# Mean squares of the dilated heads moved from VectorE to ScalarE in a two-layer decoder trunk

### Which function is being tuned?

```python
def mixer_layer(x, cos, sin, g_norm, w_in, q_norm_sb, k_norm_sb, q_norm_dil, k_norm_dil, ...):
    h = rmsnorm(x, g_norm) @ w_in
    qa, ka, va, qb, kb, vb = jnp.split(h, ...)          # six blocks of 512 columns
    o_sb = stick_breaking(rmsnorm(heads(qa), q_norm_sb), rmsnorm(heads(ka), k_norm_sb), heads(va))
    qb = apply_rope(rmsnorm(heads(qb), q_norm_dil), cos, sin)
    kb = apply_rope(rmsnorm(heads(kb), k_norm_dil), cos, sin)
    o_dil = dilated_attention(qb, kb, heads(vb))
    o = jnp.concatenate([rmsnorm(o_sb, g_out_sb), rmsnorm(o_dil, g_out_dil)], axis=-1)
    return x + o @ w_out
```

### What was edited?

For blocks n = 2 and 3 of each layer, DVE's `head_squares` is gone. ACT does that work behind taking the block out of PSUM, at i = 24 and 32: eight Squares of 128 x 128, one for each token tile and head, each with its sum taken by the accumulator (`accum_out`); then Ln of sum/128 + EPS, in one instruction with scale and bias, and Exp. EPS comes from a new column `EPS_C`, which POOL sets at the start. The old Ln and Exp of these blocks at i = 25 and 33 are gone. The counts of `ms_done` change accordingly (`MEANS`).

```diff
-ROOTS = 6
+ROOTS, MEANS = 6, 4
-A_ROOT = {9: 0, 17: 1, 25: 2, 33: 3}
+A_ROOT, A_SQ_ROOT = {9: 0, 17: 1}, {24: 2, 32: 3}
-V_SQ = {8: 0, 16: 1, 24: 2, 32: 3}
+V_SQ = {8: 0, 16: 1}
+        EPS_C = sb("epsilon", [P, 1])
             link(pool.memset(ONES[:, :], 1.0))
+            link(pool.memset(EPS_C[:, :], EPS))
                     if i in A_ROOT:
-                        roots(HSSR[:, 8 * A_ROOT[i]:8 * A_ROOT[i] + 8], r0 + A_ROOT[i])
+                        roots(HSSR[:, 8 * A_ROOT[i]:8 * A_ROOT[i] + 8], MEANS * layer + A_ROOT[i])
+                    if i in A_SQ_ROOT:
+
+                        n = A_SQ_ROOT[i]
+                        act.wait_ge(gu_free, m["gu"] + (n + 1) * TILES)
+                        for t in range(TILES):
+                            for h in range(HEADS):
+                                o, j = IN_ORDER[n] * NB + h * DH, HEADS * t + h
+                                ins = act.activation(SQ[:, t, h * DH:(h + 1) * DH], QKV[:, t, o:o + DH], ACT.Square,
+                                                     accum_out=HSS[:, 8 * n + j:8 * n + j + 1])
+                        link(ins)
+                        link(act.activation(HSSR[:, 8 * n:8 * n + 8], HSS[:, 8 * n:8 * n + 8], ACT.Ln, scale=1.0 / DH,
+                                            bias=EPS_C[:, 0:1]))
+                        act.activation(HSSR[:, 8 * n:8 * n + 8], HSSR[:, 8 * n:8 * n + 8], ACT.Exp, scale=-0.5).then_inc(root_done, 1)
```

More of the change, by code:

```diff
@@ L1208, in mixer @@
                     if i == A_ROOT_SB:
-                        roots(O_RSTD[:, 0:TILES], r0 + 4)
+                        roots(O_RSTD[:, 0:TILES], MEANS * layer + 2)
                     if i == A_O_DIL:
@@ L1226, in mixer @@
                     if i == A_ROOT_DIL:
-                        roots(O_RSTD[:, TILES:2 * TILES], r0 + 5)
+                        roots(O_RSTD[:, TILES:2 * TILES], MEANS * layer + 3)
                     if i in A_SQ_X:
```

### Where does the old version spend its time?

How to read it: one execution, slowest core, us unless ns; L and a number is a source line. 1 busy time by engine, 2 the same in 40 slices (tenths; PEclk the granted TensorE clock), 3 DMA queues, 4 the chain that set the end, 5 groups by cost and what they waited for, 6 DMA issues and landing times.

```text
span 1938.1 us, 27170 instructions
## 1 busy us (share of the span) xinstructions
PE 1913.7 (99%) x9176; PEld 1598.7 (82%) x9176; DVE 1348.5 (70%) x1580; ACT 1164.6 (60%) x1496; POOL 140.9 (7%) x152
## 2 busy tenths in 40 slices
PE   9999999999999999999999999999999999999998
PEld 7788888888887888888887888888888888888887
DVE  8686654554444455454657777898989888898996
ACT  7556543443433443444545567787878878787885
POOL 8300000000000000000200000010001100000101
PEclk9999999999999999999999999999999999999999
DMA  9555666566666666666665567999999999999997
GB/s 354 172 156 151 181 187 188 192 190 190 186 195 186 188 187 192 194 186 185 186 188 154 157 218 290 385 389 380 397 377 400 377 396 378 399 376 396 378 395 253
DMA packets 141588, 510.31 MB, mean 263 GB/s; under 512 B 15936, under 2 KB 15952, under 8 KB 140080
## 3 DMA queue, kind: packets, MB, share of 16 engines
q1 hardware_dynamic: 134288, 486.64, 72.2%
q0 software_dynamic: 7200, 22.39, 4.5%
HBM read 495.33 MB, written 13.64 MB: 263 GB/s over the span
## 4 chain that ended last, share of the span: by engine, by line
PE 90%; DVE 3%; POOL 2%; DMA 2%; ACT 2%; issue 1%; POOLq 0%; DVEq 0%; SPq 0%; ACTq 0%
PE main L598 28%; PE main L600 28%; PE main L599 28%; DMA raw_pieces<-in_ffn_moe 2%; DVE w_low L1377 1%; PE transpose L934 1%; ACT w_high L1035 1%; PE transpose L974 1%; PE transpose L616 1%; PE transpose L797 0%; PE transpose L917 0%; PE transpose L638 0%; DVE heads_scratch L1417 0%; DVE small L1418 0%; DMA heads_scratch<-in_positions 0%
## 5 line engine op out<-in xcount | busy, mean ns | idle before, releaser
L1377 DVE TENSOR_TENSOR w_low<-raw_pieces,w_high 128x1024 fp32r<-128x1024 f32 x919 | 1095.1, 1224 | 435.3 <-ACT w_high L1035 429.8
L1035 ACT ACTIVATE w_high<-raw_pieces 128x1024 fp32r<-128x1024 f32 x919 | 950.8, 1059 | 263.3 <-DMA raw_pieces<-in_ffn_dense 125.6
L598 PE MATMUL main<-w_high,xT_high 128*128 128x512 f32 (+1 forms) x1920 | 731.9, 381 | 2.9 <-DVE x_resid L1564 1.6
L600 PE MATMUL main<-w_high,xT_low 128*128 128x512 f32 (+1 forms) x1920 | 722.1, 376 | 0.0
L599 PE MATMUL main<-w_low,xT_high 128*128 128x512 f32 (+1 forms) x1920 | 721.2, 376 | 0.0
L598 PEld LDWEIGHTS main<-w_high,xT_high 128*128 128x128 f32 x1920 | 362.1, 189 | 66.5 <-issue 4.3
L600 PEld LDWEIGHTS main<-w_high,xT_low 128*128 128x128 f32 x1920 | 361.9, 188 | 66.4
L599 PEld LDWEIGHTS main<-w_low,xT_high 128*128 128x128 f32 x1920 | 362.4, 189 | 62.9
L598 PE MATMUL main<-w_high,hT_high 128*128 128x512 f32 x832 | 329.1, 396 | 0.0
L600 PE MATMUL main<-w_high,hT_low 128*128 128x512 f32 x832 | 324.6, 390 | 0.0
L599 PE MATMUL main<-w_low,hT_high 128*128 128x512 f32 x832 | 324.1, 390 | 0.0
(11 more groups left out here) (231 smaller groups left out, 818.8 us busy)
## 6 DMA issues: line engine op xcount, KB each, us to landing
raw_pieces<-in_ffn_moe SPq DMA_DIRECT2D x528, 512.0 KB, 6.3
raw_pieces<-in_ffn_dense SPq DMA_DIRECT2D x264, 512.0 KB, 3.7
raw_pieces<-in_w_in SPq DMA_DIRECT2D x96, 512.0 KB, 3.7
raw_pieces<-in_w_out SPq DMA_DIRECT2D x32, 512.0 KB, 3.6
x_resid<-in_x SPq DMA_DIRECT2D x4, 512.0 KB, 14.7
out_x<-x_resid POOLq DMA_DIRECT2D x4, 512.0 KB, 3.9
xn_rows<-token_major POOLq DMA_DIRECT2D x2, 1024.0 KB, 5.5
token_major<-in_x_t SPq DMA_DIRECT2D x1, 1024.0 KB, 9.6
```

The lines of the kernel that those rows point to most:

```text
L598: pe.matmul(out_ap, lh[ls], rh[rs], start=first, stop=False)
L600: return pe.matmul(out_ap, ll[ls], rh[rs], start=False, stop=last)
L1035: act.activation(WH[:, piece % RING, :], RAWS[:, piece % RING, :], ACT.Copy).then_inc(high_done, 1)
L1377: dve.tensor_tensor(WL[:, piece % RING, :], RAWS[:, piece % RING, :], WH[:, piece % RING, :], ALU.subtract).then_inc(low_done, 1)
```

### How fast was the old version?

| | us |
|---|---|
| median of 3 runs | 1940.07 |
| lowest and highest run | 1939.2, 1940.21 |
| the profiled execution | 1940.25 |
| its span, first to last instruction | 1938.1 |
| PE, DVE, ACT, POOL busy | 1913.7, 1348.5, 1164.6, 140.9 |
| mean granted clock of PE | 0.997 |

### What did the forecast say?

PE, busy 99%, was taken to bound the kernel, with suffix-sum waits set by DVE's queue. 5.6 us of longer waits plus 0.2 us for POOL's memset gave 5.8 us, so 1945.9 us, range 1943.2 to 1950.8.

### Faster or slower?

The edit hardly moved the run time (+0.38%).

| | us |
|---|---|
| kernel before, median of 6 runs | 1939.63 (1938.15 to 1941.02) |
| changed kernel, median of 6 runs | 1947.22 (1943.64 to 1949.24) |
| ratio | 1.0038, 95% interval 1.0027 to 1.0048 |
| profiled execution, its span | 1946.07, 1944.3 |

The change makes the kernel slower by 7.6 us, 0.38%. The forecast was 5.8 us, with a range that holds the result.

What follows compares the result with a forecast made beforehand.

Steps and rivals of the forecast that it cites:

- What bounds the kernel: PE is busy 99%; its four suffix-sum waits, 4.3 us in all, are set by DVE's own queue.
- The gain depends on ACT's chain alone: DVE loses 2.59 us four times, but its `low` waits for ACT's `high`, now behind Squares, Ln and Exp.
- The price of a Square, 0.29 us, and the 1.40 us a place: On ACT, a Square with its reading takes 0.29 us; PE's suffix sums start 1.40 us later, four times: 5.6 us.
- A: Cheap Squares on ACT: readings cost no slot, 0.20 us a Square; 2.9 us slower, 1943.0; chance 0.10.
- B: Costly Squares on ACT: each waits for the reading before it, 0.44 us; 10.4 + 0.2 us, 1950.7; chance 0.08.
- The estimate from the Trainium skill: ACTIVATE costs alone: 1.6 us for the eight Squares and about 2.7 us for the whole change.
- POOL's memset: The new memset ahead of POOL's opening chain delays PE's 3.9 us wait once: 0.2 us, at worst 0.3.
- What follows on ACT costs nothing more: ACT's later `high` of piece 31, 3.05 us late, has 14 us of cover; nothing downstream adds cost.
- The clock: Behind the suffix sums, around 90 and 120 us, the clock stays at 1.00.
- Rival C: Clock falls at PE's suffix-sum waits: all four, 11.2 us more, 1957.1; the two longer ones, 1951.5; chance 0.06.
- The warning that the prediction cites: Idle gaps between bursts of matmuls bring PE's lower clock; the 3.9 us wait agrees, the short ones do not reach it.
- Rival D: With ACT's chain short enough, DVE's relief closes all four PE waits: 4.28 us less, 1936.0; chance 0.04.

Runs made afterwards that it cites:

- squares_twice: The changed kernel with each of the eight Squares done twice, the second into scratch that nothing reads; 1963.05 us, ratio 1.0127 to the kernel before.
- both_engines: The changed kernel, in which DVE also does its old squares, sums and means of blocks 2 and 3 into unread scratch; 1947.30 us, ratio 1.0046.
- behind_high: The changed kernel with Squares, Ln and Exp one place later in ACT's queue, behind the high half of the next piece; 1934.69 us, ratio 0.9981.
- terms_first: The changed kernel with DVE making the suffix-sum operands of steps 25 and 33 ahead of those steps' low half; 1935.97 us, ratio 0.9986.
- pe_filled_less: The changed kernel with PE running 9 and 11 discarded identity matmuls while it waits for suffix-sum operands; 1944.03 us, ratio 1.0029.
- dve_behind: The kernel before, with DVE's squares of blocks 2 and 3 behind `log_terms` and ACT's roots one step later; 1943.35 us, ratio 1.0025.
- angles_first: The kernel of behind_high, with POOL making the position angles ahead of the masks; 1937.65 us, ratio 0.9995 to the kernel before.

### Why was the prediction right, and where it was not?

- *What bounds the kernel.* PE's waits at the suffix sums, set by DVE's queue: right. squares_twice turned 9.3 us of added chain work into 8.7 us of waits.
- *The gain depends on ACT's chain alone.* Right for the operands' time: both_engines left the waits at 10.2 us, and behind_high gave 3.7 us of the 4.28 that were on offer.
- *The price of a Square, 0.29 us, and the 1.40 us a place.* Right: 0.29, and 1.41 and 1.42 us. Rivals A (0.20) and B (0.44) are out. The estimate from the Trainium skill (ScalarE: Activation LUTs, What ACT_TABLE_LOAD costs), 2.7 us in all, counted the ACTIVATEs alone; the slots of the readings, 8 x 0.09 us in each of four places, make up the difference to 5.6 us. Its 186 + 0.833 x 128 = 293 ns for the ACTIVATE agrees with the 294 ns at the median here; the 0.09 us slot of the reading came from the row.
- *POOL's memset.* The operation behind it comes at 1.92 instead of 1.76 us, 0.16, as taken. But the chain that it leads varies far more by itself: PE's wait at its end, expected near 4.1 us, was 1.2 and 4.0 us in two executions of the same kernel. The term of 0.2 us is neither confirmed nor refuted.
- *What follows on ACT costs nothing more.* Right for the changed kernel: no wait of PE behind the four names ACT's later work. Once those four are gone, a little of it shows, the 1.2 and 1.2 us of terms_first against 0.5 and 0.5.
- *The clock.* This is the step that failed: the clock was to stay at 1.00 around 90 and 120 us, and it fell at both places in the first trace. Rival C failed as I had put it, all four or the longer two at 2.8 us each, but it was no rival: it comes on top. The missing term is a part of C, about half of the waits at 1.3 us. pe_filled_less has the sum without it, 5.4 us; the changed kernel stood at 7.6 and 7.8. The range held the result all the same, since it left room above the forecast for dearer Squares; they did not come, and that the clock's part fell into that room is luck. I had weighed C as a case of its own at 0.06 and left it out of the sum, though rows showed no fall at a wait of 0.85 us, a fall at 3.9, and nothing between. Where a change grows a wait into a gap that no row covers, part of the cost of a fall belongs in the sum. The warning that the prediction cites (the Trainium skill, TensorE: Matmul & The Clock Gate, section Why this matters for your kernels) concerns idle gaps between bursts of matmuls. The prediction took the short waits to be out of its reach; that held for 0.85 and 1.29 us and not for 2.26 to 2.78 us, and there the measurement decides.
- *Rival D.* A gain was to be had, but by the order and not by cheaper Squares: the wins lie in behind_high and terms_first, which break the link between ACT's chain and `log_terms` that the change had lengthened.

### What carries over to other kernels?

Moving work off a crowded engine gives nothing if the receiving engine puts it ahead of something that the crowded engine waits for; look for the item that the receiver feeds next, and put the moved work behind it. Here one position in a table is 11.5 us of 1940. When a wait of PE grows by a microsecond or two, look at the granted clock behind it as well: the wait and the clock that follows are two prices.

### What did the runs show of the hardware?

- The clock does not follow the wait's length alone. Behind waits of 2.26 to 2.78 us it fell in 7 of 12 cases, the same queue giving a fall in one run and none in the next; behind waits of 4.5 and 4.9 us in all four cases of one trace. In dve_behind it stayed up behind two waits of 1.5 us and two of 2.1 us, and fell behind one of 2.07 us. A fall of 3.4 us at the low level made the stretch 1.3 us longer.
- An accumulator read behind a 128 x 128 Square took 0.19 us but only 0.09 us of the queue (113.71 to 113.80), and the next Square with a sum of its own did not wait for its end. The changed kernel has 32 such pairs, the Square 292 to 310 ns, the read 185 to 188.
- A matmul of 128 x 128 with fp32 operands showed as two records of about 0.11 us each (36 records for 18 instructions, 4.18 us in all).
- While POOL worked through its masks in angles_first, six of DVE's subtractions of 128 x 1024 took 1.64 us in the mean, up to 2.04, instead of 1.22.
